# Last transposes of the probabilities moved ahead of the first value product in an attention tail

### Which function is being tuned?

```python
DIL_PATTERNS = ((128, 1), (512, 4), (2048, 16))    # 8 heads of 64 each
def dilated_attention(xn, k_sh, v_sh, w_q, w_o):
    q = (xn @ w_q).reshape(bsz, seq, N_DIL_GROUPS, DIL_HEADS, DIL_HEAD_DIM)
    for gi, (window, dilation) in enumerate(DIL_PATTERNS):
        o, lse = dilated_window_group(q[:, :, gi], k_sh[:, :, gi], v_sh[:, :, gi], window, dilation)
        ...
    alpha = jax.nn.softmax(jnp.stack(lses, axis=0), axis=0)
    o = jnp.sum(alpha[..., None] * jnp.stack(outs, axis=0), axis=0)
    return o.reshape(bsz, seq, ATTN_OUT_WIDTH) @ w_o
# then h = h + attention, and h = h + hier_moe(rmsnorm(h, norm_ffn_g[1]), ...)
```

### What does the change do?

In TensorE's program the four transposes of the last unit's probabilities are issued before the 16 matmuls of `far_values(0)` instead of after them. Both sets of instructions and the waits in front of them stay as they are, and no other engine's program differs.

```diff
@@ -2811,8 +2811,8 @@
                             pe.wait_ge(mask_ok, 1)
                             nc.tensor.matmul(bank[7][:, 0:P], residue[:, :], residue[:, :], start=True, stop=True).then_inc(res_mm, 1)
                         attend(v)
+            transposes(NU - 1)
             far_values(0)
-            transposes(NU - 1)
             far_values(1)
             turn(0)
             far_values(2)
```

### What did one profiled run look like?

The page is one execution under the profiler, slowest core; times in us unless marked ns, Lnnn a source line. Parts: engine busy times, 40 slices in busy tenths (PEclk is TensorE's granted clock), DMA queues, the critical chain, the costliest instruction groups (busy, mean ns, idle before and its releaser), DMA issues. The chain is left out here.

```text
span 1462.8 us, 28454 instructions
## 1 busy us (share of the span) xinstructions
PE 1346.0 (92%) x10955; PEld 1051.9 (72%) x10955; DVE 1038.8 (71%) x1399; ACT 860.9 (59%) x1315; POOL 383.6 (26%) x430
## 2 busy tenths in 40 slices
PE   5989998988899799999999699999998899999994
PEld 3476686777764678888876587878876788888772
DVE  5357674566735599999897535675465899998886
ACT  6635462545532378888785424445564588888782
POOL 1022073547640113222223200002120122223313
PEclk9999998999999999999999899999999999999997
DMA  5222300130457399999996341121141799999985
GB/s 181 86 87 87 115 30 16 32 100 15 132 198 304 124 334 387 387 385 387 374 384 228 119 133 58 59 86 59 58 144 73 245 391 386 387 385 372 374 320 176
DMA packets 160678, 299.71 MB, mean 205 GB/s; under 512 B 17069, under 2 KB 32557, under 8 KB 160576
## 3 DMA queue, kind: packets, MB, share of 16 engines
q1 hardware_dynamic: 149120, 273.62, 52.1%
q0 software_dynamic: 11232, 24.61, 4.7%
q10 hardware_dynamic: 224, 0.07, 0.0%
HBM read 279.96 MB, written 34.60 MB: 215 GB/s over the span
## 5 line engine op out<-in xcount | busy, mean ns | idle before, releaser
L1682 DVE TENSOR_TENSOR moe_wlo<-kept_raw,moe_whi 128x2048 fp32r<-128x2048 f32 x162 | 370.2, 2288 | 41.4 <-ACT moe_whi L1678 36.9
L1678 ACT ACTIVATE moe_whi<-kept_raw 128x2048 fp32r<-128x2048 f32 x192 | 365.1, 1919 | 41.6 <-DMA kept_raw<-in_moe_w_down_dram 17.4
L1689 PE MATMUL all_bank<-moe_whi,moe_xhi 128*128 128x512 f32 x512 | 203.8, 398 | 4.0 <-DVE moe_xlo L1738 4.0
L1691 PE MATMUL all_bank<-moe_whi,moe_xlo 128*128 128x512 f32 x512 | 199.5, 390 | 0.0
L1690 PE MATMUL all_bank<-moe_wlo,moe_xhi 128*128 128x512 f32 x512 | 199.4, 390 | 0.0
L1689 PEld LDWEIGHTS all_bank<-moe_whi,moe_xhi 128*128 128x128 f32 x512 | 96.0, 188 | 26.7 <-issue 4.2
L1691 PEld LDWEIGHTS all_bank<-moe_whi,moe_xlo 128*128 128x128 f32 x512 | 96.1, 188 | 20.5
L1690 PEld LDWEIGHTS all_bank<-moe_wlo,moe_xhi 128*128 128x128 f32 x512 | 96.2, 188 | 18.9
L1689 PE MATMUL all_bank<-moe_whi,moe_hhi 128*128 128x512 f32 x256 | 101.9, 398 | 4.3 <-issue 2.6
L1690 PE MATMUL all_bank<-moe_wlo,moe_hhi 128*128 128x512 f32 x256 | 100.8, 394 | 0.0
L1691 PE MATMUL all_bank<-moe_whi,moe_hlo 128*128 128x512 f32 x256 | 100.7, 393 | 0.0
(11 more groups left out here) (458 smaller groups left out, 2968.0 us busy)
## 6 DMA issues: line engine op xcount, KB each, us to landing
kept_raw<-in_moe_w_gate_dram SPq DMA_DIRECT2D x64, 1024.0 KB, 11.0
kept_raw<-in_moe_w_up_dram SPq DMA_DIRECT2D x64, 1024.0 KB, 12.3
kept_raw<-in_moe_w_down_dram SPq DMA_DIRECT2D x64, 1024.0 KB, 11.2
attn_xhat<-in_w_kv_dram SPq DMA_DIRECT2D x10, 1024.0 KB, 5.0
out_dram<-kept_raw SPq DMA_DIRECT2D x16, 512.0 KB, 5.9
attn_xhat<-in_attn_w_q_dram SPq DMA_DIRECT2D x6, 1024.0 KB, 4.9
all_h<-in_rwkv_w_k_dram SPq DMA_DIRECT2D x4, 1024.0 KB, 8.9
all_h<-in_rwkv_w_v_dram SPq DMA_DIRECT2D x4, 1024.0 KB, 5.0
```

Of the source, the lines that this page charges most:

```text
L1678: nc.scalar.activation(whi[slot % SPLITS][:, :], raw[slot % 6][:, :], ACT.Copy).then_inc(m["hi_ok"], 1)
L1682: nc.vector.tensor_tensor(wlo[slot % SPLITS][:, :], raw[slot % 6][:, :], whi[slot % SPLITS][:, :].bitcast(fp32), ALU.subtract).then_inc(m[ ...
L1689: nc.tensor.matmul(bank[b][:, :], hi[:, k0 + k, :], wh[:, k, :], start=begin and k == 0, stop=False)
L1691: ins = nc.tensor.matmul(bank[b][:, :], lo[:, k0 + k, :], wh[:, k, :], start=False, stop=end and k == 3)
```

### How fast was the old version?

| | before |
|---|---|
| median of 3 runs | 1464.47 us (1461.88 to 1465.68) |
| profiled execution, time / span | 1464.47 / 1462.8 us |
| PE / DVE / ACT / POOL busy | 92% / 71% / 59% / 26% |
| granted clock of TensorE, mean | 0.969 |
| PE busy, 1060 to 1084 us | 22.43 of 24.00 us |
| PE busy, 1096 to 1120 us | 23.80 of 24.00 us |

### Faster or slower?

Run time went up by 0.66%.

| | before | after |
|---|---|---|
| median | 1464.37 us (1461.88 to 1465.68) | 1473.0 us (1471.8 to 1475.96) |
| ratio | | 1.0066, 95% interval 1.005 to 1.0084 |
| span of the profiled execution | 1462.8 us | 1473.9 us |
| PE busy | 1346.0 us | 1358.6 us |
| busy: DVE / ACT | 1038.8 / 860.9 us | 1038.3 / 861.1 us |

The kernel became 8.6 us slower by these medians of four executions each. The ratio goes by sixteen executions of the kernel after; their median is 1474.2 us, 9.8 us above the kernel before. The instructions are the same, VectorE and ScalarE are busy as long as before, but TensorE's busy time grew by 12.6 us: its matmuls took longer.

The account below looks back on a forecast made before the run. The prediction took TensorE to set the pace up to 1085 us, then waits for ScalarE's softmax or the step before; 1464.5 + 1.6 = 1466.1 us, range 1462.5 to 1469.0.

Parts of the forecast that it names:

- The sum for the order: TensorE behind the moved transposes: `far_values(0)` no longer hidden in a wait, +1.74 less 0.0 to 0.2, about +1.6 us.
- the clock's term in the sum: TensorE's granted clock behind the longer wait: no term in the sum; matmul groups kept at 1.74 us.
- The growth of the idle stretch: TensorE's wait ahead of the last unit's transposes: said to grow from 0.84 to about 2.6 us.
- The rival: Lower granted clock from the longer idle stretch or later phase: 1469 us; slower by over 0.3% had chance 0.11.
- That the shift reaches the end whole: Products, norm, routing and expert weights after the change: the about 1.6 us delay reaches the end unabsorbed, giving 1466.1 us.

### Why the prediction missed

**The main cause.** The moved transposes leave TensorE idle for 2.57 us, where it used to fill all but 0.84 us with the 16 matmuls of `far_values(0)`. Near the end of that wait the granted clock fell from 1.00 to 0.50, and it stayed there for about 20 us in the profiled execution. With the same order and the wait filled with useless matmuls the kernel took 1462.83 us, ratio 1.0005 (0.9986 to 1.0024) to the kernel before, and the clock stayed at 1.00; with the wait left empty and 15 of the 16 matmuls left out it took 1468.71 us, ratio 1.0047 (1.0029 to 1.0065). The changed kernel's ratio is 1.0066 (1.005 to 1.0084). The clock is thus the larger part of the loss, the order the smaller.

**The sum for the order: right to 0.2 us.** The prediction said that the group comes out of the shadow of a wait and costs 1.74 us less at most 0.2, about 1.6 us. With the changed order and the wait filled, the time from the last transposes to the first store of the normalised tokens was 26.74 us against 25.29 before: 1.45 us. In the changed kernel it was 36.47 us, 11.18 more than before. The rest, 11.18 - 1.45 = 9.7 us, is the clock. An estimate from the rows agrees: 20 us at 0.50 would cost 10 us if all work took twice as long, and 16 value matmuls took 3.52 us against 1.90, 1.85 times as long, by which 20 us cost 9.2.

**The step that failed: the clock's term in the sum, put at nothing.** The growth of the idle stretch was right: the prediction gave it as 0.84 to about 2.6 us, and it was 2.57. But it counted the stretch only as time in which TensorE would have waited anyway, and took the rates of the rows before, 1.74 us a group at clock 1.00, for a TensorE that had just worked 0.67 of 4.10 us. So the sum of 1.6 us held no term for a lower clock. That term measured 9.7 us in the changed kernel, and 7.46 us on the same stretch where 15 of the 16 matmuls were left out.

**The rival: named, but too cheap and too unlikely.** The strongest way to slower in the prediction was a lower granted clock after the longer idle stretch, priced at two stretches of 4 us and 1.4 us each, 1469 us in all, and given a part of the chance of 0.11. The mechanism is what happened. The price came from a dip in the routing of the experts, where the mean clock was 0.64 over 4 us. In the changed kernel and in three variants of it the low clock lasted 17 to 20 us; from the wait to the output projection, 14 to 17 us, TensorE did only small matmuls, of 64 columns with a load of weights each, and transposes. With 14 matmuls of 512 columns put right behind the last transposes the clock was back some 2 us after the first of them, and the low stretch lasted 3.4 us. In the changed kernel the first such matmuls are those of the output projection, from 1103.89 us, and near 1107.6 the clock was back. So the size of the loss here goes with the distance from the wait to the next dense work, the matmuls of 512 columns. In the kernel before, the same kind of small matmuls ran for 7.3 us at a clock of 1.00, and it did not fall.

The Trainium skill, "TensorE: Matmul & The Clock Gate", section "What's actually happening", says it this way round: "the default state is throttled, and activity releases the throttle." The trace agrees in part: with 0.67 us of work in 4.10 us the clock went to 1.2 GHz, and some 3.7 us after the first matmul of 512 columns it was back at 2.4 GHz. But the 16.7 us ahead of that matmul, in which the records show TensorE busy throughout with transposes and matmuls of 64 columns, did not release it.

**That the shift reaches the end whole: right.** From the store to the experts' first load of down weights the changed kernel took 34.46 us against 32.82, and from there to the end 315.7 against 316.8. In all, the way from the store to the end took 350.2 us against 349.6, so nothing absorbed the delay. The part of 1.64 us goes with another low stretch, in the routing (stretches, with the columns length, busy PE, PEld, DVE, ACT, POOL, granted clock, DMA; kernel before and then after):

```profile
1140.50:1146.00 5.50, 5.50 (x36) 5.50 (x37) 2.98 (x5) 0.00 (x0) 1.12 (x1) 0.69 0.22 62
```

```profile
1141.50:1149.50 8.00, 7.14 (x37) 7.10 (x38) 5.30 (x27) 7.21 (x6) 2.38 (x7) 0.57 0.73 257
```

This one was low in both kernels and longer in the changed one. It does not belong to the main cause by what the other traces show: in three variants in which the clock fell in the same wait, of 1.73 to 2.67 us there, and stayed low for 17 to 20 us, the way from the store to that load took 32.82 to 33.03 us, as in the kernel before. What made it longer in this trace stays open.

**The other side.** That the later order would hold up VectorE and ScalarE by more than the group itself was tested, by the changed order with the wait filled, and is not so: with the clock at 1.00 the order cost 1.45 us, less than the group's 1.74.

What stays open is how short the idle stretch must be. At 0.84 us behind 16 small matmuls the clock held, and so it did in the same kernel near 1070 us, after an idle stretch of 1.29 us behind the projection and the scores. At 1.73 us behind eight value matmuls it fell in the execution profiled, ratio 1.0064 (1.0037 to 1.009); the runs of that kernel lie between 1465.8 and 1476.1 us, wide enough that it may not fall in the same way in all, though their granted clock, 0.964 on average against 0.971 in the kernel before, suggests that it fell in most. Open too is what in the matmuls of 512 columns brought the clock back, as they differ from the value matmuls in columns and in number format.

### What carries over to other kernels?

Work that fills a wait of TensorE can be worth more than its own duration: here it also kept the granted clock up for what follows. Before moving such work, look at how long the engine then stands still and what comes behind the wait; if that is a row of small matmuls, a fallen clock may be paid over all of them, up to the next matmuls of 512 columns (here 1.45 us for the order and 7 to 10 for the clock). If the order must change, a useless copy of the same matmuls in the wait can be tried: here it took the measurable loss away (ratio 1.0005, 0.9986 to 1.0024), though it gained nothing on the kernel before.

### What was not expected of the hardware?

- With an idle stretch of 1.73 us behind 1.00 us of small matmuls the clock fell to 0.50 in the one execution traced; I had expected it to hold there.
- At 0.50, TensorE was busy without a break for 13.7 to 16.7 us by the records of four kernels, with transposes and matmuls of 64 columns, and the clock did not come back; in these and in the kernel with 14 matmuls added it came back some 2 to 3.7 us after the first 512-column matmul. The same mix ran for 7.3 us at a clock of 1.00 in the kernel before, and the clock stayed there.
- 14 added matmuls of 512 columns, which nothing uses, made the stretch from the last transposes to the store 5.1 us shorter (31.36 against 36.47 us).
